# Moving GpSimd's transfer issues behind the next block's sums in the second products of six feed-forward parts

### What is the reference?

```python
def swiglu(h, w1, w3, w2):
    return (jax.nn.silu(h @ w1) * (h @ w3)) @ w2          # D_MODEL 1024, D_FF 2816, 256 tokens

def swiglu_2(h, w_in, w_out):
    gate, up = jnp.split(h @ w_in, 2, axis=-1)
    return (jax.nn.silu(gate) * up) @ w_out

def second_block(...):
    ...
    mod = (cond @ w_ada[l] + b_ada[l]).reshape(B, N_SUB, 3, D_MODEL)   # the modulation: shift, scale and gate
    y = swiglu_2(modulate(x, mod, 0), ffn_w_in[l, 0], ffn_w_out[l, 0])
    x = layer_norm(DN_ALPHA * x + 0.5 * sub_gate(mod, 0) * y, ln_g[l, 0], ln_b[l, 0])
    ...
```

### What does the change do?

After `combine_result` has made the sums t1 and t3 of block b, it no longer issues the modulation transfers that belong to block b. These are issued by a new function behind the sums of block b + 1; the transfers of the last block are issued behind those of the block before it. What each issue waits for, and which rows it issues, is as before. In addition the sums of block 1 wait until VectorE has made both of its sums of block 0.

```diff
                 elif b == 1:
                     pool.wait_ge(s_fourth_product, f * CHUNKS + CHUNKS)
+                    pool.wait_ge(s_weights_combined_twice, 2 * f * len(PAIRS) + 2)
                 else:
                     pool.wait_ge(s_result_block, f * len(PAIRS) + b - 1)
...
                 W(combined_result(b, 2, pairs), b22, b12, ALU.subtract).then_inc(s_weights_combined, 1)
+
+            def ada_issue_in_results(s, f, b):
+
                 ada_issue(ada_before(f) + ADA_IN_UNITS[f] + sum(ADA_IN_CHUNKS[f]) + sum(ADA_IN_RESULTS[f][:b]),
                           most_before_mixer(s, f))
...
                     for b in range(len(PAIRS)):
                         combine_result(s, f, b)
+                        if b:
+                            ada_issue_in_results(s, f, b - 1)
+                    ada_issue_in_results(s, f, len(PAIRS) - 1)
```

### Where does the old version spend its time?

One profiled execution on the slowest core, in us unless ns is written; L12 is line 12 of the kernel. 1 busy time (PEld: TensorE's weight loads), 2 busy tenths in 40 slices (PEclk: granted clock), 3 DMA queues, 4 the chain that ended last, 5 costly groups with the idle time before them and its releaser, 6 DMA issues.

```text
span 2089.9 us, 24734 instructions
## 1 busy us (share of the span) xinstructions
PE 2052.5 (98%) x9716; PEld 1668.5 (80%) x9716; DVE 1247.6 (60%) x2540; ACT 421.3 (20%) x803; POOL 655.0 (31%) x480
## 2 busy tenths in 40 slices
PE   7999999999999999999999999999999999999997
PEld 4876888688876888687799888588868868988865
DVE  6555577736666356746544667776676643645445
ACT  3334211021110011033130311031102323122101
POOL 0100366303653365300050066405650003204540
PEclk9999999999999999999999999999999999999998
DMA  9673476775768564733334466766574343444432
GB/s 380 254 272 121 192 283 268 276 254 215 301 237 305 216 249 175 293 140 107 155 126 187 166 242 268 281 227 245 223 279 173 142 161 121 162 143 180 151 136 76
DMA packets 61556, 437.90 MB, mean 210 GB/s; under 512 B 6977, under 2 KB 8769, under 8 KB 40449
## 3 DMA queue, kind: packets, MB, share of 16 engines
q1 hardware_dynamic: 28608, 317.82, 39.8%
q0 software_dynamic: 32256, 117.45, 15.5%
q10 hardware_dynamic: 576, 1.05, 0.2%
HBM read 434.20 MB, written 2.10 MB: 209 GB/s over the span
## 4 chain that ended last, share of the span: by engine, by line
PE 90%; DVE 5%; DMA 2%; POOL 1%; issue 1%; SPq 1%; ACT 0%; DVEq 0%; POOLq 0%; ACTq 0%
PE lin L2160 23%; PE small_ps L2306 18%; PE lin L2306 13%; PE small_ps L2371 6%; PE lin L2407 5%; PE small_ps L2160 5%; PE lin L2371 5%; PE lin L2641 3%; PE lin L2658 3%; PE pstat L2283 1%; PE lin L2566 1%; PE small_ps L2703 1%; DMA ada_ring<-in_ada 1%; DVE proj L1313 1%; DMA rec<-in_ada_pe 1%
## 5 line engine op out<-in xcount | busy, mean ns | idle before, releaser
L2160 PE MATMUL lin<-h,ring 128*128 128x256 f32 x1536 | 337.9, 381 | 2.4 <-ACT h L1143 2.4
L2160 PEld LDWEIGHTS lin<-h,ring 128*128 128x128 f32 x1536 | 291.5, 191 | 44.1 <-issue 5.0
L707 POOL DMA_DIRECT2D ada_ring<-in_ada x224 | 121.3, 542 | 570.2 <-DVE sums L1249 524.8
L1249 DVE CUSTOM_DVE_ANT_0 ada_ring<-ada_ring,crow 128x1024 f32<-128x1024 f32 x224 | 265.6, 1219 | 38.3 <-DMA ada_ring<-in_ada 37.8
L753 POOL TENSOR_TENSOR proj<-ring 128x1024 f32<-128x1024 f32 x51 | 120.2, 2356 | 401.8 <-PE lin L2306 240.0
L2306 PE MATMUL small_ps<-ring,h 128*128 128x256 f32 x864 | 195.5, 379 | 0.4
L2306 PEld LDWEIGHTS small_ps<-ring,h 128*128 128x128 f32 x864 | 163.9, 190 | 23.7 <-issue 1.5
L2306 PE MATMUL lin<-proj,sq 128*128 128x256 f32 x672 | 153.9, 379 | 0.0
L2306 PEld LDWEIGHTS lin<-proj,sq 128*128 128x128 f32 x672 | 127.7, 190 | 17.4
L2160 PE MATMUL lin<-rec,ring 128*128 128x258 f32 (+2 forms) x592 | 135.9, 380 | 0.0
L728 POOL TENSOR_TENSOR ada_ring<-ring 128x1024 f32<-128x1024 f32 x6 | 14.2, 2360 | 367.8 <-PE small_ps L2283 352.4
(11 more groups left out here) (486 smaller groups left out, 3316.5 us busy)
## 6 DMA issues: line engine op xcount, KB each, us to landing
ring<-in_w SPq DMA_DIRECT2D x66, 2048.0 KB, 8.7
ada_ring<-in_ada POOLq DMA_DIRECT2D x224, 512.0 KB, 6.2
ring<-in_w2a SPq DMA_DIRECT2D x30, 1536.0 KB, 7.9
ring<-in_gates SPq DMA_DIRECT2D x12, 2048.0 KB, 7.8
ring<-in_w2d SPq DMA_DIRECT2D x12, 1408.0 KB, 7.6
ring<-in_mproj SPq DMA_DIRECT2D x8, 2048.0 KB, 8.2
ring<-in_mtok SPq DMA_DIRECT2D x4, 2048.0 KB, 7.9
ring<-in_branch SPq DMA_DIRECT2D x4, 2048.0 KB, 7.9
```

The source lines that it names most:

```text
L707: pool.dma_start(ada_ring[n % ADA_SLOTS][:], I["ada"][n]).then_inc(s_ada_dma[n % ADA_SLOTS], 16)
L1249: V.tensor_tensor_reduce(w, w, crow[:, 0 if s < FIRST2 else 1], 1.0, 0.0, ALU.mult, ALU.add, sums[:, s % 3, b:b + 1]).then_inc(s_ada_used, 1)
L2160: ins = mm(dst, w[:, lo:lo + m], rhs(k), start=k == 0, stop=k == nk - 1)
```

### What were the times without the change?

| | before |
|---|---|
| median of 3 runs | 2094.24 us (2094.21 to 2095.82) |
| the profiled execution's own time | 2091.71 us |
| its span | 2089.9 us |
| PE busy | 2052.5 us (98%) |
| DVE busy | 1247.6 us (60%) |
| POOL busy | 655.0 us (31%) |
| PE's share of the chain that ended last | 90% |
| DVE's and POOL's shares of it | 5% and 1% |
| ada transfers issued by POOL | 224 of 512 KB, 6.2 us to landing |

### What was expected?

The prediction took TensorE to bound the kernel. Removing its waits for VectorE's sums, 0.9 + 1.5 + 1.2 = 3.6 us off 2094.24, gave a forecast of 2090.7 us, range 2088.6 to 2094.6.

### Faster or slower?

New time over old: 1.0059, so slower.

| | before | after |
|---|---|---|
| median | 2094.22 us (2093.73 to 2095.82, 4 runs) | 2106.54 us (2104.84 to 2109.08, 4 runs) |
| ratio | | 1.0059, 95% interval 1.0047 to 1.0071 |
| span of the profiled execution | 2089.9 us | 2104.7 us |
| PE's waits for VectorE's sums of blocks, second products | 3.6 us | 12.1 us |

The change made the kernel 12.3 us slower, 0.6%. The profiled spans differ by 14.8 us, since the profiled execution of before (2091.71 us) lies 2.5 us under its median.

What follows compares the result with a forecast made beforehand.

Steps and rivals of the forecast that it cites:

- The step that failed: Whole change: nothing is added but a wait GpSimd has time for; transfers issued later leave operands some 8 us ahead of need.
- the gain in the fourth stretch: Fourth stretch: TensorE's 1.5 us wait goes, as GpSimd starts block 1's sums about 4 us earlier and finishes before VectorE's 8-column sum.
- The reading of the second stretch: Second stretch: a transfer issue 3.28 us late stood ahead of block 2's sums; putting these first removes a 0.9 us wait.
- The rival named: Five modulation stretches: block 2's sums hold up VectorE's block 1 t2 and t4, TensorE waits 1 to 1.6 us each; slower 0.09.
- The 3.97 us that the prediction read for the sum of 8 columns: Fourth stretch before: VectorE's 8-column sum took 3.97 us because GpSimd's sums of block 1 ran beside it.
- block 2's sums go first: Second stretch: block 2's sums now run ahead of the late transfer issue, removing TensorE's 0.9 us wait.
- its wait of 1.2 us: Sixth stretch: the new wait parts GpSimd's block 1 sums from VectorE's block 0 t4, removing 1.2 us.
- its wait of 0.9 us for block 2's t4: Second stretch: TensorE's 0.9 us wait for VectorE's sums, forecast to go with the new order.
- The later transfers: Middle of a stretch: transfers issued up to one block later, operands still some 8 us ahead of need; no cost.

### Why was the prediction wrong?

I forecast 2090.7 us, 3.6 us faster, and 9% for slower by over 0.2%; it became 2106.5 us, 12.3 us slower.

**The main cause.** In each stretch, the second products of one feed-forward part, GpSimd makes t1 and t3 of a block, VectorE t2 and then t4, and TensorE waits for t4. GpSimd's sums of block 2 now run before VectorE is done with block 1, and VectorE is held up through both of them: in the first two stretches in block 1's t2, 4.1 and 4.3 us in place of 0.95, in the fourth and fifth in an instruction of 8 columns ahead of it, for the modulation, 3.96 and 3.94 us in place of 0.17. It still loses time beside block 1's sums too, 3.2 us in each of the four, so that it meets four of GpSimd's sums where it met at most two before. Block 1's t4 is then 2.5 to 3.5 us later and TensorE waits 2.2, 2.2, 4.5 and 3.2 us in four of six stretches, 12.1 us against 3.6 us of such waits before; behind three of the four it ran at the lower clock for a while, another 5.1 us. In the kernel before, the same sums of block 2 stood in GpSimd's order behind transfer issues that waited until VectorE had used its buffers, and that came after VectorE's t2 and t4 of block 1. The issue's wait was what kept the engines apart, and moving the issues took it away. With the changed order kept, and only block 2's sums held until VectorE had made block 1's, the kernel took 2094.23 us, and the waits for block 1's t4 were 0.7 us, though VectorE still lost its time beside block 1's sums: without the meeting with block 2's there is no loss. The share of the clock is read from the traces alone; no run changed it by itself.

**The step that failed** is the one that said nothing is added but a wait, and that the operands stand some 8 us ahead of need: the sum had no term for VectorE being held up longer. Block 1's t4 had no such room. In the trace of before it was ready 0.3, 1.3, 1.1 and 0.0 us ahead of need in the first, second, third and fifth stretches, and 1.5 us late in the fourth. Of the 2.5 to 3.5 us by which it came later in the four stretches, 2.2 to 3.2 reached TensorE.

With it fell the gain in the fourth stretch, where GpSimd was to start block 1's sums about 4 us earlier and be done before VectorE's sum of 8 columns. GpSimd did start them 4.4 us earlier, and they were done 9.1 us into the stretch. But VectorE came to its sum of 8 columns only at 10.7 us, before 7.7, since two of its three reductions of the modulation now ran beside block 1's sums; and there it met block 2's. I had taken the reductions for undisturbed: in the trace of before they always took 1.22 us. That was because none of them ran beside a sum of GpSimd's, not because they don't mind. Beside GpSimd's sums they took 2.82 us and the sums up to 2.79. In the first stretch GpSimd started block 1's sums 3 us earlier (3.7 us into it, 6.7 before) and was done only 1.1 us earlier (9.1 and 10.2); VectorE reached block 1's t2 at 10.4, before 11.1; block 2's sums, which used to begin at 16.2, now began at 10.1.

The reading of the second stretch was off in size: the 3.28 us are the whole idle time of GpSimd before that issue, which elsewhere idles 0.58, so it was 2.7 us late.

**The rival named** was this very meeting, priced at 1 to 1.6 us in five stretches, 2096 to 2099 us. The mechanism was right and its size too small: 1.6 us is what a wait for one of GpSimd's sums costs (2.55 us in place of 0.95), and I took it that VectorE's sums would slip in between GpSimd's, as one did in the sixth stretch before. They did not; they waited through two. The 3.97 us that the prediction read for the sum of 8 columns was already such a hold through two sums. And the lower clock behind the waits was not in the sum at all. I should have seen that "block 2's sums go first" in the list of gains and "block 2's sums meet VectorE" in the list of risks are the same event.

**What was right.** The sixth stretch, which has no modulation, lost its wait of 1.2 us. The second lost its wait of 0.9 us for block 2's t4; with the new wait alone, on the old order, that one stayed at 0.9. The new wait is free: alone on the kernel before it gave 2094.31 us, ratio 0.9995 (0.9982 to 1.0007). The later transfers did not cost: VectorE's waits for them rose from 37.8 to 57.7 us, but with 57.1 us of them the changed kernel, with block 2's sums held back until VectorE had made block 1's, ran as fast as the kernel before.

**Neither half did it alone.** The new order without the wait took 2097.65 us; its waits, 1.2 us in each of six stretches, are for block 0, because there GpSimd's block 1 meets VectorE's block 0. With the first issues put back ahead of block 1's sums and the later ones left behind, it was 2108.69 us and 14.2 us of waits for block 1: that kernel has no reductions beside block 1's sums, so it need not be they that lose the time there; VectorE was held up in t2 or ahead of it, through three or four sums in a row (6.05 to 7.47 us) in four of the five stretches with a wait. What is needed is that block 2's sums are free to run before VectorE is done with block 1.

### What carries over to other kernels?

A wait that looks like an accident of program order may be what keeps two engines out of each other's way: before moving it, write down for each piece of work that it held back at what time it will now run, and beside what. An instruction that always shows its shortest time has only been shown to be undisturbed where it ran; ask whether the engine that could disturb it was waiting. And a collision that is shifted by one block is not solved: with block 1 protected, block 2's t4 took 4.60 us and ate the gain.

### What did the runs show of the hardware?

A VectorE sum with both inputs in SBUF took 0.95 us alone, 2.55 us where it waited for one of GpSimd's sums, 4.1 us for two and 6.05 us for three that stood in a row, and an 8-column instruction took 7.47 us for four, in the kernel with the first issues put back: a waiting VectorE was passed over by GpSimd's next sum, though each takes only 1.8 us. It was not always so: beside the reductions VectorE had its turn after one sum (2.82 us). What decides between the two no run shows.

In the third stretch after the change VectorE came first by 0.07 us (timeline after):

```profile
837.58 0.95 DVE L1320 TENSOR_TENSOR proj<-ring,proj 128x768 f32<-128x768 f32 x1
837.65 2.54 POOL L774 TENSOR_TENSOR proj<-ring 128x768 f32<-128x768 f32 x1 [1.12 <-PE lin L2378]
838.57 2.45 DVE L1322 TENSOR_TENSOR proj<-ring,proj 128x768 f32<-128x768 f32 x1
```

t2 took 0.95 us, GpSimd's sum paid, and t4 waited for that one sum alone; TensorE did not wait in this stretch. To come first was not always enough. The 8-column sum of 3.96 us began 0.35 us ahead of GpSimd's first sum (1322.13 and 1322.48), and so did, by 0.20 us (374.44 and 374.64), the t4 of 4.60 us in the kernel that held block 2's sums back. Both ended behind two sums; in both cases GpSimd was issuing a transfer when VectorE began (1321.94 for 0.53 us). Nor did the size of the VectorE instruction matter there. The Trainium skill, page "SBUF — State Buffer", section "Who interferes with whom", says that a VectorE instruction with two SBUF inputs contends with a GpSimd instruction that reads SBUF; the traces agree with that, by 0.95 against 2.55 us. The Trainium skill, same page, section "SBUF: two separate sides", says that whichever starts first gets the shared ports for the whole instruction and the other blocks. The third stretch agrees, by 0.95 us for the t2 that came first; the 3.96 and 4.60 us of instructions that began ahead of GpSimd's sums do not. That a VectorE instruction can wait through several of GpSimd's the Trainium skill doesn't say there; the 4.1 and 6.05 us show it.

The clock fell to its lower level behind waits of TensorE of 2.2, 4.5 and 3.2 us, and held behind another of 2.2 us in the same execution. In the kernel with the first issues put back it held behind waits of 2.2, 2.2, 1.5 and 3.5 us and was at the lower level behind one of 4.8.
